# Moving the transposes and the convolution at block ends into the next block's K loop

## The edit

The transposes of each residual block run after chunk 1 of the following block, also when that block belongs to the next phase. Those of the mixer's gated block, and the convolution on VectorE with its copies on ScalarE, run after chunk 1 of the next group's Q, or of the first block of the output product; the split of the convolution's result follows at chunk 3 (ScalarE) and 4 (VectorE). The transpose of a head comes one chunk later (step 5h + 8 in place of 5h + 7), which puts that of the last head of a group after the last chunk of X. The loops over residual block pairs and over mixer groups are written out instead of being loops of the engines.

```diff
-            def gate_up(ch, pr, tbx, c, first=False, start=False):
+            def gate_up(ch, pr, tbx, c, first=False, start=False, early=None):
                 for second in range(2):
                     banks_free(pr + c, second)
                     for k in range(CD):
                         if first and second == 0:
                             pe.wait_ge(turned_lo, tbx + k + 1)
                         unit(ch + 2 * CD * c + CD * second, second, xT_hi, xT_lo, CD, k)
+                        if early and second == 0 and k == 1:
+                            early()
                         if start and second == 0 and k + 2 < XG:
                             turn_x(k + 2)
 
-            def residual(ch, pr, tb, hi, lo, chunks, ready, order=None, final=False):
-                def pair(i, last=False):
+            def residual(ch, pr, tb, hi, lo, chunks, ready, order=None, final=False, early=None):
+
+                for i in range(XG // 2):
                     for second in range(2):
                         banks_free(pr + i, second)
                         base = ch + 2 * chunks * i + chunks * second
-                        whole = chunks - RING if last and second == 1 else chunks
+                        whole = chunks - RING if final and i == XG // 2 - 1 and second == 1 else chunks
                         for k in range(whole):
                             if second == 0:
                                 ready(k)
                             unit(base, second, hi, lo, chunks, k, order)
-                            if second == 1 and k == 1 and not final:
-                                turn_drained(tb + 4 * i, pr + i, 0)
+                            if k == 1 and second == 0 and i == 0 and early:
+                                early()
+                            if k == 1 and (second or i) and not final:
+                                turn_drained(tb + 4 * i + 2 * second - 2, pr + i + second - 1, 1 - second)
 
                         for t in range(TT):
                             for k in range(whole, chunks):
                                 unit(base, second, hi, lo, chunks, k, order, tiles=(t,))
-                    if not final:
-                        turn_drained(tb + 4 * i + 2, pr + i, 1)
-
-                with pe.Fori(0, XG // 2 - final) as i:
-                    pair(i)
-                if final:
-                    pair(XG // 2 - 1, last=True)
-
-            def feed_forward(ch, pr, tbx, hid, ch_down, pr_down, tb_next, start, final):
-                gate_up(ch, pr, tbx, 0, first=True, start=start)
+
+            def feed_forward(ch, pr, tbx, hid, ch_down, pr_down, tb_next, start, final, early=None):
+                gate_up(ch, pr, tbx, 0, first=True, start=start, early=early)
...
 
 
-            with pe.Fori(0, J) as j:
+            def turn_gated(j):
+
+                for t in range(TT):
+                    pe.wait_ge(drained[1], (PR_MIX + 3 * j + 2) * TT + t + 1)
+                    turn(part_s[C], (5, 6), t, conv_turned)
+
+            for j in range(J):
                 ch, pair, hb, tb, jb = CH_MIX + 6 * CD * j, PR_MIX + 3 * j, HJ * j, TB_HEAD + HJ * j, 4 * j
                 for u in (Q, K, V, B, C, X):
                     banks_free(pair + u // 2, u % 2)
@@ -446,11 +442,16 @@
                         if u == Q and k >= CD - 2:
                             pe.wait_ge(turned_lo, TB_XM + k + 1)
                         unit(ch + CD * u, u % 2, xT_hi, xT_lo, CD, k)
+                        if u == Q and k == 1:
+                            if j == 0:
+                                turn_drained(TB_XM + 2 * (XG - 1), PR_DOWN1 + XG // 2 - 1, 1)
+                            else:
+                                turn_gated(j - 1)
                         s = CD * (u - B) + k
                         for h in range(HJ):
                             if s == 5 * h + 5:
                                 head_out(hb, h, pair)
-                            if s == 5 * h + 7:
+                            if s == 5 * h + 8:
                                 turn_head(hb, h)
                             if s == 5 * h:
                                 turn_qk(hb, tb, pair, h)
@@ -463,10 +464,6 @@
                             pe.wait_ge(masked, hb + 3)
                             for t in range(TT):
                                 turn(part_s[B], (5, 6), t, conv_turned)
-                pe.wait_ge(masked, hb + HJ)
-                for t in range(TT):
-                    pe.wait_ge(drained[1], (pair + 2) * TT + t + 1)
-                    turn(part_s[C], (5, 6), t, conv_turned)
 
             def ready(k):
                 if k == 0:
@@ -475,8 +472,10 @@
                     pe.wait_ge(conv_lo, 1)
                 if k == 6:
                     pe.wait_ge(conv_lo, 2)
-            residual(CH_OUT, PR_OUT, TB_X2, yT_hi, yT_lo, CD, order=OUT_ORDER, ready=ready)
-            feed_forward(CH_FFN2, PR_FFN2, TB_X2, GROUPS, CH_DOWN2, PR_DOWN2, None, False, True)
+            residual(CH_OUT, PR_OUT, TB_X2, yT_hi, yT_lo, CD, order=OUT_ORDER, ready=ready,
+                     early=lambda: turn_gated(J - 1))
+            feed_forward(CH_FFN2, PR_FFN2, TB_X2, GROUPS, CH_DOWN2, PR_DOWN2, None, False, True,
+                         early=lambda: turn_drained(TB_X2 + 2 * (XG - 1), PR_OUT + XG // 2 - 1, 1))
...
+            def split_drained(tb, r, g):
+
+                act.wait_ge(gcol_ready, r + g + 1)
+                split_x(tb + 2 * g, T_HIGH, gcol, xT_hi, BT * g)
+
+            def residual(ch, pr, tb, q, r, chunks, final, hid=None, early=None):
+                for i in range(XG // 2):
+                    for second in range(2):
+                        g = i * 2 + second
+                        end = final and g == XG - 1
+                        for k in range(chunks):
+                            if not (end and k >= chunks - RING):
+                                high(ch + chunks * g + k + RING, (chunks * g + k) % RING)
+                            if early and g == 0:
+                                early(k)
+                            if k == 1 and g > 0 and not final:
+                                split_drained(tb, r, g - 1)
+                            if hid is not None and g == 0 and k == 4:
+                                split_hidden(hid, GROUPS - 1)
+                        squares(turn_in, q + g, lambda t: act.wait_ge(drained[second], (pr + i) * TT + t + 1), last=end)
+
+            def split_gated(j):
+
+                for b in range(2):
+                    act.wait_ge(conv_turned, 4 * j + b + 3)
+                    act.activation(upad[:, 2 * b:2 * b + 2, 2:SEQ + 2], bank[5 + b][:].rearrange("p (a n) -> p a n", a=2),
+                                   ACT.Copy).then_inc(conv_copied, 1)
+
+            def split_conv(j):
+
+                act.wait_ge(conv_ready, j + 1)
+                act.activation(yT_hi[:, bass.ds(j * BT, BT), :], conv[:], ACT.Copy).then_inc(conv_hi, 1)
+
+            def last_conv(k):
+                if k == 1:
+                    split_gated(J - 1)
+                if k == 3:
+                    split_conv(J - 1)
...
+                        if u == Q and k == 1:
+                            if j == 0:
+                                split_drained(TB_XM, 0, XG - 1)
+                            else:
+                                split_gated(j - 1)
+                        if u == Q and k == 3 and j > 0:
+                            split_conv(j - 1)
...
+            def split_drained(tb, g):
+
+                split_x(tb + 2 * g, T_HIGH, gcol, xT_hi, xT_lo, BT * g)
+
+            def residual(ch, pr, tb, q, r, chunks, factor, final, hid=None, early=None):
+                for i in range(XG // 2):
+                    for second in range(2):
+                        g = i * 2 + second
+                        end = final and g == XG - 1
+                        for k in range(chunks):
+                            if k == chunks - 1:
+                                dve.wait_ge(squares_ready, q + g)
+                                dve.wait_ge(x_saved, r + g + 1)
+                                for t in range(TT):
+                                    unit_done(ch + chunks * (g + 1), pr + i, second, t)
+                                    dve.scalar_tensor_tensor(out=turn_in[:, t], in0=bank[2 * second + t][:], scalar=factor,
+                                                             in1=x[:, t, g * W:(g + 1) * W], op0=ALU.mult, op1=ALU.add)\
+                                       .then_inc(drained[second], 1)
+                                    if end:
+                                        finish(t)
+                            if not (end and k >= chunks - RING):
+                                low(ch + chunks * g + k + RING, (chunks * g + k) % RING)
+                            if early and g == 0:
+                                early(k)
+                            if k == 1 and g > 0 and not final:
```

(122 more changed lines are left out.)

## The program it belongs to

```python
x = x + 0.5 * swiglu(rms_norm(x, ffn1_norm), w_gate1, w_up1, w_down1)     # FFN 5632
proj = rms_norm(x, mix_norm) @ w_in
b_gate, c_gate, xv, q, k, v = split(proj)                                 # 1024 columns each
y_conv = b_gate * causal_depthwise_conv(c_gate * xv, conv_w)              # 3 taps
o = softmax(q0 k0) v - lam * softmax(q1 k1) v                             # 8 heads, masked
y_attn = rms_norm(o, subln_w) * (1 - lambda_init)
x = x + concat(y_conv, y_attn) @ w_out
x = x + 0.5 * swiglu(rms_norm(x, ffn2_norm), w_gate2, w_up2, w_down2)
return rms_norm(x, final_norm)
```

## Where the time went without the edit

| | before |
|---|---|
| time, median of 3 runs | 1863.37 us (1862.76 to 1864.0) |
| span of the profiled execution | 1861.2 us |
| PE busy | 1835.5 us (99%) |
| DVE busy | 1128.0 us (61%) |
| ACT busy | 834.9 us (45%) |
| chain that ended last, PE's share | 96% |
| PEclk in all 40 slices | 9 (tenths, 9 is 90% or more) |
| one chunk in steady state (starts of two `w_hi` of ScalarE) | 614.99 to 617.74 us |
| two matmuls in a row, start to start | 617.02 to 617.24 us |
| eight transposes in the middle of a K loop | 0.87 us (at 1064.60) |
| convolution at the end of group 0, first copy to last product | 888.73 to 895.75 us |
| last head of group 1, start of its last transpose to end of `yT_lo` | 1031.73 to 1033.28 us |

### Profiler output for the unedited kernel

One profiled execution on the slowest core, in us unless ns is written; L12 is line 12 of the kernel. 1 busy time (PEld: TensorE's weight loads), 2 busy tenths in 40 slices (PEclk: granted clock), 3 DMA queues, 4 the chain that ended last, 5 costly groups with the idle time before them and its releaser, 6 DMA issues.

```text
span 1861.2 us, 24044 instructions
## 1 busy us (share of the span) xinstructions
PE 1835.5 (99%) x8184; PEld 1509.5 (81%) x8184; DVE 1128.0 (61%) x1519; ACT 834.9 (45%) x993; POOL 26.8 (1%) x36
## 2 busy tenths in 40 slices
PE   7999999999999999999999999999999999999997
PEld 6888888888888888888788788888888888888886
DVE  5666666666654554557547755666666666654554
ACT  6444444444444444455445444444444444443443
POOL 0000000000000000000000000000000000000000
PEclk9999999999999999999999999999999999999999
DMA  7666666666655556555564556666666666656653
GB/s 254 198 193 193 192 192 192 193 192 191 192 195 188 184 188 192 182 170 169 171 185 141 191 178 183 193 192 193 192 192 195 193 190 192 191 195 195 192 191 127
DMA packets 181155, 350.02 MB, mean 188 GB/s; under 512 B 10864, under 2 KB 10992, under 8 KB 180976
## 3 DMA queue, kind: packets, MB, share of 16 engines
q1 hardware_dynamic: 180672, 348.17, 61.0%
q0 software_dynamic: 144, 1.05, 0.1%
q10 hardware_dynamic: 288, 0.17, 0.1%
HBM read 347.25 MB, written 2.10 MB: 188 GB/s over the span
## 4 chain that ended last, share of the span: by engine, by line
PE 96%; DVE 1%; issue 1%; ACT 1%; DMA 1%; ACTq 0%; SPq 0%; DVEq 0%
PE bank L295 32%; PE bank L296 31%; PE bank L297 31%; PE bank L314 1%; DMA x<-in_x_dram 1%; PE bank L405 0%; ACT w_hi L489 0%; PE bank L422 0%; DVE turn_in L763 0%; PE bank L391 0%; DVE conv L871 0%; PE bank L413 0%; PE bank L430 0%; DVE nt L695 0%; DVE w_lo L659 0%
## 5 line engine op out<-in xcount | busy, mean ns | idle before, releaser
L659 DVE TENSOR_TENSOR w_lo<-raw,w_hi 128x1024 fp32r<-128x1024 f32 x656 | 808.7, 1235 | 694.3 <-ACT w_hi L489 692.4
L489 ACT ACTIVATE w_hi<-raw 128x1024 fp32r<-128x1024 f32 x656 | 693.3, 1059 | 875.8 <-PE bank L297 863.6
L295 PE MATMUL bank<-w_hi,xT_hi 128*128 128x512 f32 x1792 | 702.4, 392 | 1.6 <-DVE w_lo L659 1.5
L297 PE MATMUL bank<-w_hi,xT_lo 128*128 128x512 f32 x1792 | 698.4, 390 | 0.0
L296 PE MATMUL bank<-w_lo,xT_hi 128*128 128x512 f32 x1792 | 698.0, 390 | 0.0
L295 PEld LDWEIGHTS bank<-w_hi,xT_hi 128*128 128x128 f32 x1792 | 336.9, 188 | 73.8 <-issue 3.2
L297 PEld LDWEIGHTS bank<-w_hi,xT_lo 128*128 128x128 f32 x1792 | 336.8, 188 | 70.4
L296 PEld LDWEIGHTS bank<-w_lo,xT_hi 128*128 128x128 f32 x1792 | 337.1, 188 | 69.1
L295 PE MATMUL bank<-w_hi,hT_hi 128*128 128x512 f32 x704 | 276.7, 393 | 0.1
L296 PE MATMUL bank<-w_lo,hT_hi 128*128 128x512 f32 x704 | 275.8, 392 | 0.0
L297 PE MATMUL bank<-w_hi,hT_lo 128*128 128x512 f32 x704 | 274.2, 389 | 0.0
(11 more groups left out here) (95 smaller groups left out, 420.7 us busy)
## 6 DMA issues: line engine op xcount, KB each, us to landing
raw<-in_ffn_w_gate_dram SPq DMA_DIRECT2D x176, 512.0 KB, 3.8
raw<-in_ffn_w_up_dram SPq DMA_DIRECT2D x176, 512.0 KB, 3.7
raw<-in_ffn_w_down_dram SPq DMA_DIRECT2D x176, 512.0 KB, 3.8
raw<-in_w_in_dram SPq DMA_DIRECT2D x96, 512.0 KB, 3.7
raw<-in_w_out_dram SPq DMA_DIRECT2D x32, 512.0 KB, 3.8
x<-in_x_dram SPq DMA_DIRECT2D x4, 512.0 KB, 10.3
out_dram<-x SPq DMA_DIRECT2D x8, 256.0 KB, 3.2
gfin<-in_final_norm_dram POOLq DMA_DIRECT2D x1, 1024.0 KB, 9.6
```

What stands on the lines that cost most here:

```text
L295: pe.matmul(acc, hi[:, kt, ts], w_hi[slot][:, kk], start=(k == 0 and kk == 0), stop=False)
L297: mm = pe.matmul(acc, lo[:, kt, ts], w_hi[slot][:, kk], start=False, stop=(k == chunks - 1 and kk == KC - 1))
L489: act.activation(w_hi[slot][:], raw[slot][:], ACT.Copy).then_inc(hi_ready, 1)
L659: dve.tensor_tensor(w_lo[slot][:], raw[slot][:], w_hi[slot][:].bitcast(F32), ALU.subtract)\
```

## A guess before measuring

The prediction took TensorE to bound the kernel, so only gaps between its matmuls could be won: about 9.1 us removed less 2.8 us of new waits, 6.3 us net, giving 1857.2 us, range 1855.0 to 1861.0.

## Timing with the edit

Run time stayed within half a per cent, down by 0.44%.

The kernel takes 1855.03 us (median of 4 runs, 1854.68 to 1855.46) against 1863.07 us before (median of 4, 1862.54 to 1864.0): 8.0 us less, ratio 0.9956 with a 95% interval of 0.9944 to 0.9969. The profiled span went from 1861.2 to 1853.2 us.

The account below looks back on a forecast made before the run.

Parts of the forecast that it names:

- Only gaps between matmuls can be won: Whole kernel: TensorE is on 96% of the chain that ended last and its matmul and transpose count stays.
- Residual block ends: At four residual block ends, TensorE idles 0.87 us each around the transposes; removing this wins 3.5 us.
- TensorE's wait for the weights' low part (`w_lo`) after the convolution: In the mixer, TensorE's wait for `w_lo` after the convolution, 1.5 us in the records, is removed.
- End of mixer group 0: Per group end, a 0.94 us gap and transposes 0.44 us too long; also the `w_lo` and head scaling waits.
- The output product: New waits: 1.5 us at chunk 0 for the last head, 1.3 us at chunk 6 for the convolution's split.
- idle time at the end of group 1: At a mixer group's end, a 0.94 us gap and transposes 0.44 us too long; twice, 2.8 us.
- waiting for the head's scaling: TensorE's wait for head scaling, 1.0 us in the records, some 1.3 us by starts, is removed.
- The sum: Over the whole kernel, about 9.1 us of removed gaps less 2.8 us of new waits: 6.3 us net.
- The way to a slower time: In Q and output product, convolution holds VectorE and ScalarE, weight ring runs dry: about 1868 us; slower by over 0.2%: 0.04.

## Looking back

### Why the prediction was right in its direction and wrong about what it was summing

The main cause of the 8.0 us is that the change turns loops of the engines over block pairs and mixer groups into straight code: with the loops alone written out and nothing moved, the kernel took 1858.66 us against 1863.07 us, 4.4 us of the 8.0. The largest single part is one turn of VectorE's loop over the mixer's groups; with that loop alone written out the kernel took 1860.94 us, against 1863.27 us for the kernel before on the same chip. Moving the residual blocks' transposes into the next K loop gives a further 2.8 us (1855.88 us with the loops and these moves). Moving the gated transposes and the convolution is worth 0.8 us by the trace, and the later head transpose nothing that the times show (1855.30 us without it, 1855.03 us with it; by the trace a net loss of 0.54 us). The loops come first in this account: no run made the moves with the loops kept, so how much of the 4.4 us the moves alone would have won stays open.

The forecast was 1857.2 us, 6.2 us below before, in a range of 1855.0 to 1861.0 us; the kernel came out at its lower edge. Point by point:

- **"Only gaps between matmuls can be won": right.** TensorE carried 96% of the chain before and 98% after, with the same 8,184 matmuls and transposes.
- **Residual block ends, 3.5 us expected: right in size, wrong in part of its cause.** The four stretches of TensorE's timeline with such an end lost 1.02, 0.92, 0.97 and 0.69 us, 3.6 us. The forecast put all of it down to waiting for VectorE's drain. 0.8 us of it came with written-out loops and no move: the transposes themselves didn't get shorter, but the next matmul followed 0.92 us after their start and not 1.21 us. With TensorE's loops alone written out three of the four ends lost 0.27, 0.22 and 0.29 us, so this part of the idle time behind the transposes belonged to TensorE's own loop.
- **TensorE's wait for the weights' low part (`w_lo`) after the convolution, 1.5 us: it went, but not for the reason given.** The forecast counted it among the costs of work standing at the group's end, here the convolution. With VectorE's loop written out and the convolution left in place, the gap of 1.91 us between two matmuls was gone. VectorE had stood idle for 1.88 us between its last subtraction of one turn and the first of the next, at the turn of its own loop. This is the step that failed: a wait was put down to the work ahead of it, without asking why the engine was idle behind that work, and the written-out loops, which stood in the diff, got no term at all where they measured 4.4 us.
- **End of mixer group 0: 3.5 us expected, 4.04 us measured.** Written-out loops give 2.41 us of it, moving the gated transposes and the convolution 1.10 us, and the later head transpose 0.52 us.
- **The output product, 2.8 us of new waits: right.** It waits 1.65 us for the last head and 1.27 us for the convolution's split, estimated at 1.5 and 1.3 us. With both waits taken away the kernel took 1852.62 us, and the stretch there got 2.77 us shorter. From the kernel before to the changed one that stretch got 0.80 us longer, against 0.75 us by the forecast's terms (2.8 us of new waits, less 1.4 us of idle time at the end of group 1 and 0.65 us of waiting for the head's scaling).
- **The sum.** In the stretches that the change touches the trace shows 6.84 us, against the 6.3 us forecast. Its terms mix the records' lengths with their starts. Read by starts throughout, the eight transposes in the middle of a K loop cost 0.80 us (1064.43 to the next matmul at 1065.23) and not 0.87 us, and the gaps of the kernel before come to 3.59 us at the residual ends, 2.97 us at the group ends, 1.42 us ahead of the heads' transposes and 1.68 us for `w_lo`: 9.66 us, and less 2.92 us of new waits 6.74 us. The other 1.2 us between the two spans lie before the second block of the first down product (0.5 us, in unchanged code whose start varied by 1.4 us among eight traces) and behind the start of the last matmul (0.66 us, gone wherever TensorE's loops were written out, see below), and the forecast had no term for either. So the gaps were listed nearly in full, but part of them had another owner than the one named; that the sum came near the truth all the same is partly luck, since the change happens to remove both owners at once.
- **The way to a slower time**, in which the convolution starves the weight ring inside the K loop, didn't come about. In Q of group 1 VectorE finished the convolution at 897.26 us and split three chunks in a row right after it, and TensorE didn't wait.

The Trainium skill, "Runtime: NRT & Kernel Launch", section "Instruction fetch mechanics", says that a taken branch to code outside the two pages that an engine holds forces a fetch before it can go on. The trace agrees for VectorE, as far as it goes: its branch ran at 897.36 us, a packet of 8 KB on an instruction queue at 898.38 us, and its next instruction at 900.26 us, and with the loop written out neither the idle 1.88 us nor such a packet is there. On TensorE it was something else: the instruction queue whose packets rose from 26 to 37 when TensorE's loops were written out has none between 612.93 and 765.17 us in the kernel before, though TensorE's residual loop turned at about 619 us, so the 0.3 us there are no such load.

### What to carry to other kernels

When an engine is idle at the place where its loop turns, and the releaser that the row names had been done long before, write out that one loop and look again before moving any work: here that was worth 2.3 us without a single operation moved. Read a diff for what it does to control flow as well as to order, and give each its own term. And when work moves behind the next block's first chunks, look at what that block's later chunks need from it: here waits of 1.65 and 1.27 us came with the move, and a finer semaphore count and one chunk's earlier split took them off again.

### What the runs showed that was not expected

- A loop's turn costs very different times by engine and place: at the end of mixer group 0, 1.88 us idle on VectorE, whose next instruction came 2.9 us after its branch; 0.27 us from the branch to the next instruction on ScalarE; and at block ends about 0.2 to 0.4 us between transposes and the next matmul on TensorE.
- The time from the start of the last matmul to the end was 10.89 and 10.94 us in the two traces in which TensorE's loops stood (the kernel before, and VectorE's loop alone written out), and 10.15 to 10.23 us in the six in which they were written out. The code of the stores is the same; their median time from issue to landing was 3.2 us in the former and 2.5 to 2.6 us in the latter. What links the two stays open.
- The start varies in the same code: the first transposes of the first down product began between 560.25 and 561.67 us in the eight traces. Matmuls start 0.43 us apart there at first, and 0.23 us apart later; the kernel before had its first matmuls at the slow pace until 17.44 us, the kernel after until 15.43 us. The traces' records of a granted clock at its full level begin there, at 17.53 and 15.75 us. From the transposes that follow (17.95 and 17.43 us) to the second block of the first down product the two kernels take the same time within 0.02 us, so the 0.5 us of the start lie in these first 18 us.
